# Index keys ahead of the keys, reordered first rows, paired merge blocks and a wider down projection in a hybrid decoder block

## What was changed

- Stage 0: the norm of a tile (S) and its transposes (X) are placed separately among the units of V (`tile,block`). From tile 7 on the order is X(t), unit (t,0), S(t+1), units (t,1) and (t,2), X(t+1).
- The index keys' block comes ahead of the keys' blocks, with the copy of the index keys to the upper 64 partitions, the split and spread of the head weights and the signs among the key units.
- The parts of the bias table start at the thirteenth key unit, 8 in 5 units, one query parity after the other; `skew` is split by parity, and its first half is queued after the twenty-fifth key unit.
- The head weights' buffers move to where the query tiles are written later.
- In the merge, a block of `w_proj_a` and the same block of `w_proj_b` share one ring slot (eight chunks each).
- The down projection takes 512 output columns a bank, in blocks of 8, 8 and 6 chunks, in place of 256 in blocks of 16 and 6.

```diff
@@ -240,8 +240,8 @@
     bl = {}
     bl['v'] = [o.block('w_in', 8 + b, 256) for b in range(4)]
+    bl['ki'] = o.block('w_ki', 0, 80)
     bl['k'] = [o.block('w_in', 4 + b, 256) for b in range(4)]
-    bl['ki'] = o.block('w_ki', 0, 80)
     bl['q1'] = [o.block('w_in', b, 256) for b in range(4)]
     bl['qi1'] = [o.block('w_in', 12 + b, 256) for b in range(4)]
     bl['qi0'] = [o.block('w_in', 12 + b, 256) for b in range(4)]
@@ -283,22 +283,25 @@
     xstep(1)
     xtr(0)
     tiles = [(CHUNK_OF[t // 4], t % 4) for t in range(16)]
-    order = [(0, 0), (1, 0), (2, 0), (3, 0), (0, 1), (1, 1), (2, 1), (3, 1), (4, 0), (4, 1), (5, 0), (5, 1),
-             (0, 2), (1, 2), (2, 2), (3, 2), (4, 2), (5, 2), (6, 0), (6, 1), (6, 2), (7, 0), (7, 1), (7, 2)]
-    order += [(t, b) for t in range(8, 16) for b in range(3)]
-    before = {0: 1, 1: 2, 2: 3, 6: 4, 8: 5, 14: 6, 18: 7, 21: 8}
-    before.update({3 * t: t + 1 for t in range(8, 15)})
-
-    def rows(t):
-        xtr(t)
+
+    begin = 'X1 00 10 S2 01 11 X2 20 S3 21 02 X3 12 22 30 S4 31 32 X4 40 S5 41 42 X5 50 S6 51 52 X6 60 S7 61 62 X7'
+    for t in range(7, 16):
+        begin += ' %d,0' % t
         if t + 1 < 16:
-            xstep(t + 1)
-        if t == 12:
-            o.add('table_loads')
-    for n_, (t, b) in enumerate(order):
-        if n_ in before:
-            d.add(0.5, lambda t=before[n_]: rows(t))
-        tm(d, 'v', (b,) + tiles[t], bl['v'][b], 256)
+            begin += ' S%d' % (t + 1)
+        begin += ' %d,1 %d,2' % (t, t)
+        if t + 1 < 16:
+            begin += ' X%d' % (t + 1)
+    for what in begin.split():
+        if what[0] == 'S':
+            d.add(0, lambda t=int(what[1:]): xstep(t))
+            if what == 'S13':
+                d.add(0, lambda: o.add('table_loads'))
+        elif what[0] == 'X':
+            d.add(0.5, lambda t=int(what[1:]): xtr(t))
+        else:
+            t, b = (int(i) for i in (what.split(',') if ',' in what else what))
+            tm(d, 'v', (b,) + tiles[t], bl['v'][b], 256)
     for t, (hx, i) in enumerate(tiles):
         tm(d, 'v', (3, hx, i), bl['v'][3], 256)
         if t == 8:
@@ -308,35 +311,39 @@
         bank = (4, 7)[part]
         o.add('table', q, h, part, bank=bank, free=o.bank_open[bank], n=o.cnt['e1'])
         o.opens(bank, 'e1')
-    parts = [(q, h, p) for h in range(8) for q in range(2) for p in range(2)]
-    for b in range(4):
-        for cc in range(2):
-            for i, hx in enumerate(CHUNK_OF):
-                fm(d, 'k', (b, cc, hx), bl['k'][b])
-                d.add(0.2, lambda a=parts[(2 * b + cc) * 4 + i]: table_part(*a))
-    d.add(0, lambda: o.add('skew'))
-    def ki_done(u):
-        o.at['ki_mm'] = u.n + 1
-    for hx in CHUNK_OF:
-        fm(d, 'ki', (hx,), bl['ki'], after=ki_done)
-    for b in range(4):
-        for cc in range(2):
-            fm(d, 'q', (b, cc, 1), bl['q1'][b])
-            if (b, cc) == (0, 0):
-                d.add(0, lambda: o.add('wsplit'))
-            if b in (1, 2):
-                d.add(0.9, lambda n=b - 1, a=cc: spread(n, a))
-
     def spread(n, a):
         bank = (4, 7)[a]
         o.add('spread', n, a, bank=bank, free=o.bank_open[bank], n=2 * n + a)
         o.opens(bank, 'wmask')
-    d.add(0, lambda: o.add('kdup'))
+    for hx in CHUNK_OF:
+        fm(d, 'ki', (hx,), bl['ki'])
+
+    def k_done(u):
+        o.at['k_mm'] = u.n + 1
+    parts = [(q, h, p) for q in range(2) for h in range(8) for p in range(2)]
+    for b in range(4):
+        for cc in range(2):
+            for i, hx in enumerate(CHUNK_OF):
+                fm(d, 'k', (b, cc, hx), bl['k'][b], after=k_done)
+                n = (2 * b + cc) * 4 + i
+                if n == 1:
+                    d.add(0, lambda: (o.add('kdup'), o.add('wsplit')))
+                if n in (4, 6, 8, 10):
+                    d.add(0.9, lambda n=n: spread((n - 4) // 4, n // 2 % 2))
+                if n == 12:
+                    d.add(0, lambda: o.add('signs'))
+                if n >= 12:
+                    for a in parts[(n - 12) * 8 // 5:(n - 11) * 8 // 5]:
+                        d.add(0.2, lambda a=a: table_part(*a))
+                if n == 24:
+                    d.add(0, lambda: o.add('skew', 0))
+    d.add(0, lambda: (o.add('skew', 1), o.add('smat', 7, 0), o.add('smat', 6, 0)))
+    for b in range(4):
+        for cc in range(2):
+            fm(d, 'q', (b, cc, 1), bl['q1'][b])
     for b in range(4):
         for cc in range(2):
             fm(d, 'qi', (b, cc, 1), bl['qi1'][b])
-            if (b, cc) == (0, 0):
-                d.add(0, lambda: (o.add('signs'), o.add('smat', 7, 0), o.add('smat', 6, 0)))
     return d
@@ -736,7 +743,7 @@
     seq = ['a0', 'a1', 'b0', 'b1']
     for c2 in range(2, 8):
         seq += ['a%d' % c2, 'b%d' % c2]
-    pblk = {s: o.block('w_pa' if s[0] == 'a' else 'w_pb', int(s[1]), 256, K=8) for s in seq}
+    pblk = [o.block('w_pab', c2, 256) for c2 in range(8)]
     for b in range(4):
         for tt in range(8):
             tm(d, 'vb', (b, tt), vbb[b], 256)
@@ -763,7 +770,7 @@
                 if s in ('a0', 'a1'):
                     d.add(0.3, lambda zi=zi: z(zi))
                     zi += 1
-                d.unit('pa' if s[0] == 'a' else 'pb', (c2, cc, n), pblk[s], 8, 1.0)
+                d.unit('pa' if s[0] == 'a' else 'pb', (c2, cc, n), pblk[c2], 8, 1.0)
         if s[0] == 'b' and c2 + 2 < 8:
             d.add(0, lambda c2=c2: gl_load(c2 + 2))
     ob = [o.block('w_out', b, 256) for b in range(8)]
@@ -804,7 +811,7 @@
             if f0 + nf == 22:
                 o.opens(tt, 'down')
         o.todo[blk] += 1
-        d.add(nf * 0.5, piece)
+        d.add(nf * 1.0, piece)
     for fp in range(2):
         for fl in range(11):
@@ -826,9 +833,9 @@
                     for cc in range(2):
                         for n in range(2):
                             fm(d, kind, (f2, cc, n), blk)
-        for dblk in range(8):
-            for f0, nf in ((0, 16), (16, 6)):
-                blk = o.block('w_down', dblk, 256, row0=(fp * 22 + f0) * 128, K=nf)
+        for dblk in range(4):
+            for f0, nf in ((0, 8), (8, 8), (16, 6)):
+                blk = o.block('w_down', dblk, 512, row0=(fp * 22 + f0) * 128, K=nf)
                 for tt in range(8):
                     down(blk, fp, dblk, f0, nf, tt)
     d.run()
...
...
...
@@ -958,10 +966,10 @@
         qT = R(95.5, 16 * KB, BF16, "p (h t) -> p h t", h=8)
         out_aT = qT
         qiT = [R(111.5 + 8 * i, 8 * KB, BF16, "p (x c) -> p x c", c=128) for i in range(2)]
-        wT = R(111.5, 4 * KB, F32)
-        w_parts = [R(115.5, 2 * KB), R(117.5, 2 * KB), R(202.5, 2 * KB)]
-        wtmp = R(204.5, 2 * KB, F32, "p (x q) -> p x q", q=16)
-        wl = R(206.5, 512, F32, "p (x a) -> p x a", a=2)
+        wT = R(95.5, 4 * KB, F32)
+        w_parts = [R(99.5 + 2 * i, 2 * KB) for i in range(3)]
+        wtmp = R(105.5, 2 * KB, F32, "p (x q) -> p x q", q=16)
+        wl = R(107.5, 512, F32, "p (x a) -> p x a", a=2)
         hX = [R(127.5 + 16 * i, 16 * KB, BF16, "p (c t) -> p c t", c=16) for i in range(4)]
         GB = R(191.5, 8 * KB, F32)
         SQ = R(199.5, 1 * KB)
@@ -1078,7 +1086,8 @@
                 else:
                     t, n = (out_aT if kind == 'pa' else uT), p[2]
                     cc, src = p[1], t[:, :, n * 512:(n + 1) * 512]
-                return out, lambda c: slot[:, c, cc * 128:(cc + 1) * 128], lambda c: src[:, c, :]
+                k0 = 8 if kind == 'pb' else 0
+                return out, lambda c: slot[:, k0 + c, cc * 128:(cc + 1) * 128], lambda c: src[:, c, :]
             def wait_source(u):
                 kind, p = u.kind, u.p
@@ -1119,9 +1128,9 @@
                         q.wait_ge(H[u.free[0]], u.free[1])
                     q.wait_ge(H['w%d' % o.slot_of[u.blk]], o.landed[u.blk])
                     q.wait_ge(H['u'], 44 * (fp + 1))
-                    slot = RING[o.slot_of[u.blk]]
+                    slot = WIDE[o.slot_of[u.blk]]
                     for c in range(nf):
-                        ins = e.matmul(psb[tt][:, 0:256], aT[:, f0 + c, tt * 128:(tt + 1) * 128], slot[:, c, 0:256],
+                        ins = e.matmul(psb[tt], aT[:, f0 + c, tt * 128:(tt + 1) * 128], slot[:, c, :],
                                        start=(f0 + c == 0), stop=(f0 + c == 21))
                     ins.then_inc(SEM['mm'])
                 elif kind == 'normed':
@@ -1342,7 +1351,8 @@
                     b, cc, n = u.p
                     q.wait_ge(H['mm'], u.n + 1)
                     if n == 0:
-                        q.wait_ge(H['absw'], 1)
+                        for i in range(4):
+                            q.wait_ge(H['F%d' % i], 64)
                     c0 = 16 * (2 * b + cc)
                     e.activation(out=qiT[n][:, :, c0:c0 + 16], in_=psb[u.bank].rearrange("p (x q) -> p x q", q=16),
                                  func=AF.Copy).then_inc(SEM['qi'])
@@ -1407,9 +1417,7 @@
```

(53 more changed lines are left out.)

## The computation

```python
def reference(x, ...):                       # x (4, 2048, 2048) float32
    h = _rmsnorm(x, norm1_g)
    q, k, v, q_i, k_i, w_i, u_b, v_b, g_a, g_b = split(h @ w_in)
    #  1024 1024 1024 1024  64  16  1024 1024 2048 2048 columns
    q, k, k_i = _rmsnorm(q per head), _rmsnorm(k per head), _rmsnorm(k_i)
    # indexer: I[t,s] = sum over 16 heads of w_i[t,h] * relu(q_i[t,h] . k_i[s]); the top 256 causal keys
    # attention of 8 heads of 128 over the selected keys, with a T5 bias by distance
    out_a = _sparse_attention(q, k, v, q_i, k_i, w_i, rel_bias)
    out_b = _chunked_sgu(gelu(u_b), gelu(v_b), w_spatial, b_spatial, sgu_norm_g)
    x = x + (sigmoid(g_a) * (out_a @ w_proj_a) + sigmoid(g_b) * (out_b @ w_proj_b)) @ w_out
    h = _rmsnorm(x, norm2_g)
    return x + (silu(h @ w_ffn_gate) * (h @ w_ffn_up)) @ w_ffn_down      # D_FF 5632
```

## Baseline

| what | value |
|---|---|
| timed runs | 2167.12, 2376.49 and 2510.53 us |
| profiled execution, its time | 2175.43 us |
| its span, slowest core | 2173.9 us (all cores: 2149.4 to 2173.9) |
| TensorE busy | 2057.4 us, 95% |
| VectorE, ScalarE busy | 724.0 us, 599.4 us |
| TensorE busy in 0 to 30, 30 to 60, 60 to 100, 100 to 150 us | 6.47, 18.48, 36.38, 46.23 us |
| granted clock in 30 to 60 us, and in 350 to 400 us | 0.72, 0.83 |
| TensorE's wait for the scaling of the first rows (L1399), 0 to 150 us | 42.4 us in 13 waits |
| TensorE's wait for the index keys' second copy (one DMA) | 18.4 us in one wait |

### Profiler output for the unedited kernel

How to read it: one execution, slowest core, us unless ns; L and a number is a source line. 1 busy time by engine, 2 the same in 40 slices (tenths; PEclk the granted TensorE clock), 3 DMA queues, 4 the chain that set the end, 5 groups by cost and what they waited for, 6 DMA issues and landing times.

```text
span 2173.9 us, 34824 instructions; the slowest of 8 cores (2149.4 to 2173.9 us)
## 1 busy us (share of the span) xinstructions
PE 2057.4 (95%) x13510; PEld 1207.1 (56%) x13510; DVE 724.0 (33%) x1396; ACT 599.4 (28%) x1053; POOL 142.8 (7%) x273
## 2 busy tenths in 40 slices
PE   3999999699999989998999899999999999999999
PEld 2885444234444444754468744444588644444888
DVE  2431132478888874016542410110111101100111
ACT  3534553578777642240000410000000000000000
POOL 0000001000000000000000000000000000000000
PEclk8999999899999999999999999999999999999999
DMA  8561149453333345832997144444344444443564
GB/s 218 152 108 33 33 78 151 85 90 84 90 92 98 93 107 136 210 69 44 260 228 177 31 87 78 78 78 76 55 74 81 86 78 78 78 78 66 104 118 122
DMA packets 80528, 221.72 MB, mean 102 GB/s; under 512 B 15408, under 2 KB 18096, under 8 KB 78064
## 3 DMA queue, kind: packets, MB, share of 16 engines
q0 software_dynamic: 38736, 137.34, 37.4%
q1 hardware_dynamic: 41632, 82.16, 11.6%
HBM read 328.20 MB, written 29.88 MB: 165 GB/s over the span
## 4 chain that ended last, share of the span: by engine, by line
PE 72%; DVE 12%; issue 4%; DMA 4%; ACT 3%; SPq 3%; DVEq 0%; ACTq 0%; POOL 0%; POOLq 0%
PE ps L1113 55%; PE ps L1124 14%; DVE arena L1503 5%; SPq L1695 3%; ACT arena L1263 2%; DVE arena L1399 1%; PE ps L1172 1%; DVE arena L1539 1%; DMA arena<-w_in 1%; DVE arena L1506 1%; DMA arena<-escr 1%; ACT arena L1303 1%; DMA arena<-arena 1%; PE ps L1145 1%; DVE arena L1543 1%
## 5 line engine op out<-in xcount | busy, mean ns | idle before, releaser
L1113 PE MATMUL ps<-arena 128*128 128x512 bf16 (+2 forms) x8256 | 1569.1, 348 | 2.9 <-DVE arena L1443 2.0
L1113 PEld LDWEIGHTS ps<-arena 128*128 128x128 bf16 (+1 forms) x8256 | 798.9, 98 | 682.1 <-issue 33.2
L1124 PE MATMUL ps<-arena 128*128 128x256 bf16 x2816 | 307.7, 273 | 2.0 <-DVE arena L1623 2.0
L1124 PEld LDWEIGHTS ps<-arena 128*128 128x128 bf16 x2816 | 275.4, 98 | 34.8 <-issue 3.0
L1376 ACT ACTIVATE arena<-ps 128x512 f32<-128x512 f32 x88 | 52.5, 597 | 690.7 <-PE ps L1113 690.7
L1623 DVE TENSOR_TENSOR arena<-ps,arena 128x512 bf16<-128x512 f32 x88 | 60.8, 691 | 540.5 <-PE ps L1113 540.5
L1503 DVE TENSOR_SCALAR_CACHE_REDUCE arena<-arena 128x2048 bf16<-128x2048 f32 (+6 forms) x112 | 172.6, 1541 | 5.4 <-DVE arena L1506 0.3
L1303 ACT ACTIVATE arena<-ps,arena 128x512 bf16<-128x512 f32 (+1 forms) x266 | 156.6, 658 | 56.8 <-PE ps L1172 55.5
L1630 DVE TENSOR_TENSOR arena<-arena,ps 128x256 f32<-128x256 f32 x128 | 53.8, 421 | 255.3 <-PE ps L1124 255.3
L1263 ACT ACTIVATE arena<-arena 128x2048 bf16<-128x2048 f32 x24 | 45.7, 1905 | 246.8 <-DVE arena L1617 228.3
L1323 ACT ACTIVATE arena<-ps,arena 128x512 bf16<-128x512 f32 (+1 forms) x160 | 94.9, 657 | 42.3 <-PE ps L1203 42.1
(11 more groups left out here) (105 smaller groups left out, 834.0 us busy)
## 6 DMA issues: line engine op xcount, KB each, us to landing
arena<-w_in POOLq DMA_DIRECT2D x96, 512.0 KB, 8.5
arena<-w_gate POOLq DMA_DIRECT2D x44, 512.0 KB, 7.0
arena<-w_up POOLq DMA_DIRECT2D x44, 512.0 KB, 6.1
arena<-x_perm SPq DMA_DIRECT2D x16, 1024.0 KB, 6.3
gscr<-arena SPq DMA_DIRECT2D x64, 256.0 KB, 3.4
arena<-gscr SPq DMA_DIRECT2D x64, 256.0 KB, 7.6
arena<-w_down POOLq DMA_DIRECT2D x32, 512.0 KB, 8.0
arena<-x_perm SPq DMA_DIRECT2D x32, 256.0 KB, 14.6
```

The source lines that it names most:

```text
L1113: ins = e.matmul(out, lhs(c), rhs(c), start=(c == 0), stop=(c == u.mms - 1))
L1124: ins = e.matmul(psb[tt][:, 0:256], aT[:, f0 + c, tt * 128:(tt + 1) * 128], slot[:, c, 0:256], start=(f0 + c == 0), stop=(f0 + c == 21))
```

## Measured

The kernel now needs 1.6% more time.

The changed kernel takes 2203.27 us (2202.07 to 2204.88). Its ratio to the kernel before is 1.0162, 95% interval 1.0137 to 1.0187: slower by some 35 us by this ratio, where the prediction's sum gave +9 (2183 us). The spans of the cores lay between 2149.4 and 2173.9 us before, and lie between 2185.7 and 2203.3 us now. Times are compared between executions in which no die ran slow at a lower clock, and the rows of the third experiment are taken from core 3, since in its profiled execution cores 4 and 5 were granted a clock of 0.81 from 60 to 200 us and the other six 1.00.

A forecast was written before the change was run, and what follows sets the result against it. TensorE, busy for 2057 of 2174 us, was taken as the bound, so the change could pay only where it waits. The terms 22 - 21 + 10 - 2 = +9 on 2175 us gave 2183 us, range 2145 to 2215.

The forecast's parts named there:

- The loop of the first rows: First rows: norm of t+1 behind unit (t,0) lengthens each tile's loop from 6.9 to 9.1-9.4 us; about +22 us.
- the strongest way to end slower: First rows' gaps lower the clock, the loop grows another 2 us and the table stall is full: about 2220 us.
- The filling at the very start: First rows: earlier filling at the very start, a deduction within the +22 us, given no figure of its own.
- The index keys' copy: Start of the attention: copying the index keys early removes TensorE's 18.4 us idle and the clock drop; about -21 us.
- The stall behind the skew transfers: Key projection: table stores queue behind 24 skew transfers, stalling ScalarE, then TensorE; about +10 us, from 0 to 20.
- Down projection and merge: Down projection: 2816 matmuls become 1408 wider ones, -3 to +8 us, taken as -2; merge: no weight wait, 0.
- the term of the rows: First rows: longer loops over eleven tiles, less three units and the earlier filling; about +22 us.

The follow-up runs named there:

- the third experiment: Changed kernel with units of block 0 and block 1 exchanged from the fourth tile on, so VectorE evicts the unit ahead of a norm: 2164.76 us, ratio 0.9975.

## Looking back

### Why the direction was right and the size was not

The forecast was a small loss, +9 us by its sum on 2175, with a range of 2145 to 2215 that holds the time; the loss was some 35 us. The main cause is the order of the first rows: put alone into the kernel before it made it slower by 1.0165 (1.0142 to 1.0188), about 36 us, and with the old order put back the changed kernel took 2165.43 us, 0.9955 of before. That order makes the norm of the next tile wait in ScalarE's queue for an eviction, and TensorE, with longer gaps, ran part of these loops at half its clock.

- **The loop of the first rows: right mechanism, a little too small.** The forecast was that the norm of tile t+1, placed behind the first V unit of tile t, waits in ScalarE's queue for that unit's eviction, so that the loop grows from 6.9 to between 9.1 and 9.4 us, +22 us in all. (Eleven times 2.2 to 2.5 us, less three units of 1.75 us, is 19 to 22.) Rows of the kernel after give 9.46 us at the full clock with that chain in it: transposes, copies, unit, eviction, square. Handing the eviction ahead of the norm to VectorE, with as many units ahead of it, took the loop to 7.23 us and the kernel to 2164.76 us. That shows that the loss needs ScalarE's queue: the number of units ahead of the norm and their dependence on the copies were still there and left 0.3 us a loop of 2.56. An eviction ahead of the norm on ScalarE of a unit that needs only an earlier tile was not tried, so that the dependence, with the queue, may be needed too. The Trainium skill, "PSUM — Partial Sum Buffer", section "Engine vs sequencer instructions", says that the queues of ScalarE, VectorE and GpSimd are strict FIFO; the trace agrees, as the square follows the eviction without a gap (its start 0.28 us after the eviction's) in both forms of the loop.
- **The step that failed: the clock was left out of the sum.** It was named as the strongest way to end slower, by another 2 us a loop, not as the likely case. On core 1 six of the eleven loops from the fifth tile's transposes (64.59 us) to the last ones (179.81 us) had a mean granted clock of about 0.7 and took 11.3 us on average, five at 1.00 took 9.48: about 6 x 1.83 = 11 us. In the slow ones the unit in the chain took 3.58 us in place of 1.92. Before, TensorE was busy for 6.29 of each 7.00 us and its clock stayed at 1.00. The Trainium skill, "TensorE: Matmul & The Clock Gate", section "What's actually happening", knows only a full and a half rate, 2.4 and 1.2 GHz; the trace of these loops agrees, with 12 matmuls in a window of 1 us at a granted clock of 1.00 and 7 in one at 0.50.
- **The filling at the very start: a gain of some 3 us.** It was counted as a small gain, without a figure. Twelve units, in place of six, now run ahead of the fifth tile's transposes, six units of 1.75 us that no longer stand later (-10.5); but these transposes start at 64.59 us and not at 57.52 on the same core (+7.1), since the norms of the early tiles stand behind evictions too. The sum by the trace of this core: eleven loops of 9.48 in place of 6.92 us (+28), the lower clock (+11), and the filling (-3.4): some +36 us, what the experiment gave.
- **The index keys' copy: -21 forecast, at most some -14 to be had.** The wait of 18.4 us stood on the slowest core alone; two more waited 14.7 and 7.0 us and five not at all. Taking it away brings the kernel down to those others, not by 18.4 us: the longest span of a core without the wait was 2159.4 us, where the slowest had 2173.9. All of the change but the rows' order was worth about 10 us; the copy's share of it was not measured by itself.
- **The stall behind the skew transfers: +10 forecast, none found.** The price of up to 2.0 us each was read from 16 transfers on the slowest core, in a stretch with the DMA engines busy at a share of 0.97; the first 24 now took 0.66 us each, at a share of 0.45. The queue was free for the table's stores at 349.5 us, and ScalarE's last exponential of the table ran at 360.1 us, without a wait. What the stretch has instead are waits for a weight block, 0.2 to 3.5 us on the cores of the kernel after and up to 4.9 us with the rows' order undone.
- **Down projection and merge: -2 forecast.** TensorE's time for the down projection fell by 3.5 us (307.7 to 304.2). For the merge nothing was measured alone.

So the term of the rows was 14 us too low, 11 of them by the clock. All the other terms came to -13 by forecast and to some -10 by experiment, which is near by luck: the copy was priced too high and the stall was not there, and the two errors had opposite signs.

The whole and its parts were compared with different runs of the kernel before, so their sum does not close exactly: 36 less 10 is 26 us, the whole is 30 to 41 by its interval. Compared with each other directly, the changed kernel (2203.27 us) took 38 us more than with the old order put back and 6 us less than the new order alone (2209.49). The runs of before that the order alone was compared with lie between 2164.64 and 2179.82 us; their median is 2173.55, and the whole change is 30 us above that. A remainder of a few us stays open.

### What to carry to other kernels

Where an engine both evicts units and runs a latency chain for the next tile, look at which instruction stands directly ahead of the chain in its queue, and what that one waits for: a 0.4 us eviction cost some 2.5 us a loop here, before the clock fell, because a whole unit hung on it. Putting a unit there that another engine evicts gave nearly all of it back, with as many units between the same steps on TensorE. And a loop that leaves TensorE gaps should be priced at the lower clock too, and a wait or a price read on the slowest core alone should be looked up on the other cores first.

### What the runs showed of the hardware

With TensorE busy for 6.45 of 9.5 us, its longest gap 2.07 us, the clock did not settle: on core 1 loops at 1.00 and at a mean of 0.7 alternated over 115 us, 9.48 and 11.3 us long. With 6.29 of 7.23 us busy, and one gap of 0.94 us, it stayed at 1.00 on six cores; the two others of that execution read 0.81, in single windows of 1 us too, which is neither of the levels of 0.50 and 1.00 seen elsewhere. Why is not known.

The issue of the same skew transfers of 32 KB took 0.80 to 1.51 us each before (38.31 to 72.48 us for 48, by core), 0.66 us for the first half after the change, and 1.17 us for the second (28.10 us for 24, core 1). The DMA engines were busy at a share of 0.97 where 16 transfers took 31.83 us, 0.93 in the second half after the change and 0.45 in the first; whether that load sets the pace was not tried.
